# A hybrid trunk layer with experts: three weight sets, written-out passes, the PLE projection at the end and activation tables loaded by hand

**Profiler page.** How to read it: one execution, slowest core, us unless ns; L and a number is a source line. 1 busy time by engine, 2 the same in 40 slices (tenths; PEclk the granted TensorE clock), 3 DMA queues, 4 the chain that set the end, 5 groups by cost and what they waited for, 6 DMA issues and landing times.

```text
span 895.2 us, 11738 instructions
## 1 busy us (share of the span) xinstructions
PE 765.5 (86%) x4606; PEld 542.9 (61%) x4606; DVE 357.6 (40%) x652; ACT 297.1 (33%) x531; POOL 149.8 (17%) x191
## 2 busy tenths in 40 slices
PE   2999999998989899899999985998788787682794
PEld 2877778865677786778844553554454453341683
DVE  4433445374565665664411352212112121115565
ACT  5422234175663745644402211111001000004264
POOL 3000102242442413505000001121211211100000
PEclk9999999998999999999999986999899898896798
DMA  8232413110000000002292641799999999986001
GB/s 284 77 92 93 141 48 94 36 36 1 1 1 1 1 2 1 1 1 94 90 388 84 260 152 30 304 418 420 420 421 421 421 419 418 422 344 237 1 25 71
DMA packets 41005, 151.48 MB, mean 169 GB/s; under 512 B 5888, under 2 KB 19840, under 8 KB 28288
## 3 DMA queue, kind: packets, MB, share of 16 engines
q1 hardware_dynamic: 36352, 142.39, 40.8%
q0 software_dynamic: 4608, 8.46, 2.6%
HBM read 146.67 MB, written 12.62 MB: 178 GB/s over the span
## 4 chain that ended last, share of the span: by engine, by line
PE 52%; DMA 20%; DVE 12%; ACT 9%; issue 4%; SPq 1%; DVEq 0%; POOL 0%; POOLq 0%; ACTq 0%
DMA arena<-w_in 15%; PE psum L1458 10%; PE psum L1709 9%; PE psum L1611 6%; PE psum L1561 3%; PE psum L1454 3%; PE psum L1570 2%; PE psum L1674 2%; DMA arena<-gate_w_in 2%; ACT parts L838 1%; PE psum L1770 1%; PE psum L1517 1%; PE psum L1490 1%; DVE arena L1145 1%; PE psum L1726 1%
## 5 line engine op out<-in xcount | busy, mean ns | idle before, releaser
L1709 PE MATMUL psum<-arena 128*64 128x256 f32 x1024 | 130.8, 420 | 31.4 <-DMA arena<-w_in 30.5
L1709 PEld LDWEIGHTS psum<-arena 128*64 128x64 f32 x1024 | 81.6, 152 | 86.5 <-issue 36.5
L1458 PE MATMUL psum<-parts 128*128 128x512 f32 x528 | 124.6, 395 | 3.5 <-DVE parts L1110 2.1
L1458 PEld LDWEIGHTS psum<-parts 128*128 128x128 f32 x528 | 98.6, 188 | 28.5 <-issue 8.4
L723 POOL TENSOR_TENSOR arena<-arena 128x512 f32<-128x512 f32 x40 | 55.7, 1393 | 92.8 <-issue 69.6
L1307 DVE TENSOR_TENSOR arena<-psum,arena 128x256 f32<-128x256 f32 x16 | 6.8, 424 | 151.4 <-ACT arena L964 151.4
L964 ACT ACTIVATE arena<-psum 128x256 f32<-128x256 f32 x16 | 6.1, 383 | 182.0 <-PE psum L1709 182.0
L1726 PE MATMUL psum<-arena 128*64 128x512 f32 x256 | 58.5, 598 | 8.7 <-ACT arena L966 8.7
L1611 PE MATMUL psum<-arena 128*128 128x512 f32 x128 | 56.5, 593 | 2.5 <-DMA arena<-w_out_in 2.5
L1105 DVE TENSOR_TENSOR parts<-arena,parts 128x2048 fp32r<-128x2048 f32 x13 | 30.0, 2310 | 58.7 <-ACT parts L838 58.6
L1641 PE MATMUL psum<-arena 128*128 128x128 f32 x192 | 29.7, 303 | 27.3 <-DVE arena L1357 20.1
(11 more groups left out here) (267 smaller groups left out, 1226.1 us busy)
## 6 DMA issues: line engine op xcount, KB each, us to landing
arena<-w_in SPq DMA_DIRECT2D x64, 1024.0 KB, 15.7
arena<-w2e_in SPq DMA_DIRECT2D x32, 1024.0 KB, 19.6
arena<-w_in_in SPq DMA_DIRECT2D x13, 1024.0 KB, 5.6
arena<-w_out_in SPq DMA_DIRECT2D x2, 2048.0 KB, 8.0
arena<-gate_w_in SPq DMA_DIRECT2D x1, 4096.0 KB, 17.0
arena<-y_rows SPq DMA_DIRECT2D x8, 512.0 KB, 6.7
arena<-x_in SPq DMA_DIRECT2D x4, 512.0 KB, 5.2
arena<-bias_in SPq DMA_DIRECT2D x8, 256.0 KB, 2.7
```

Of the source, the lines that this page charges most:

```text
L1458: ins = pe.matmul(zb, w[:, n % 2, k, c:c + P], h[:, k, :], start=first, stop=last)
L1709: ins = pe.matmul(bank(2 + s)[64 * e:64 * e + 64, w * DE:(w + 1) * DE], x_slot_t[s][:, k, 64 * e:64 * e + 64], (w1_sb, w3_sb)[w][s][:, e, ...
```

**Starting point.**

| what | value |
|---|---|
| time, median of 3 runs | 894.98 us (894.32 to 896.06) |
| profiled execution: its own time, and the span | 896.99 us, 895.2 us |
| busy PE / DVE / ACT / POOL | 765.5 / 357.6 / 297.1 / 149.8 us |
| DMA from 627 to 783 us | 418 to 422 GB/s |
| pair's weights; all of the kernel's traffic | 6 x 1024 KB; 151.48 MB |
| gather, scatter of a pair's rows: issue to landing | 9.4 us, 8.1 us (median of 16) |
| PE clock granted, mean; lowest stretches | 0.946; 0.66 (540 to 560 us), 0.51 (820 to 840 us) |
| table load of ScalarE | 1.283 us |
| split of the gate's weights on VectorE (L1347) | 814.13 to 823.03 us |

**Computes.**

```python
h = h + concat(y_rwkv, y_att) @ w_out                          # 512 x 1024
t = rms_norm(h, norm_ffn_w)
g = argmax(softmax(t @ wg + bg))                               # 1 of 4 groups
top_v, top_i = top_k(softmax((t @ we + be)[group g]), 2)       # 2 of its 8 experts
combine = p_g * top_v / sum(top_v)
for e in experts:                                              # 32, D_EXPERT = 256
    hid = silu(t @ w1[e]) * (t @ w3[e]) * combine[:, e]
    h  += hid @ w2[e]
gate = sigmoid(rms_norm(h, norm_ple_w) @ ple_gate_w + ple_gate_b)
h = h + gate * (p @ ple_proj_w)                                # p: 512 x 256
return rms_norm(h, final_norm_w)
```

**Patch.** Pair i takes weight set i % 3. The third set lies where `n_feat`, the scaled tokens and the PLE tiles lay, so pair 2 is loaded after the output projection, and the PLE loads, its products and its tiles move behind the pairs. The passes are written out instead of looped, so slot numbers are read in place and GpSimd copies none. The first gathers stand ahead of the branch; the count of overflowing tokens is formed earlier. The combine weight is no longer multiplied into the gathered rows, but goes into the Silu's scale and the product behind it. The gate's weights are loaded in four parts after the up products of pair 14, and split by rows of 1024, scaled by the norm weight; two parts are split between pairs 14 and 15. ScalarE's tables are loaded by explicit instructions, each ahead of the wait before its function. Square sums go to PSUM in the routing stage. The diff, cut to its core:

```diff
...
+        NSET = 3
+        w1_sb = [grid(b, 2, KD, DE) for b in (0, 104, 152)]
+        w3_sb = [grid(b, 2, KD, DE) for b in (16, 120, 168)]
+        w2_sb = [grid(b, 2, KE, D) for b in (32, 136, 60)]
+        x_slot = [grid(184, XW), grid(184 + XW / 256, XW)]
+        x_slot_t = [grid(192.125, KD, P), grid(196.125, KD, P)]
+        y_slot = [grid(76, D), grid(200.125, D)]
+        hid = [grid(204.25, DE), grid(205.25, DE)]
+        hid_t = [grid(206.25, KE, P), grid(48 + (K_LEVEL + 512) / 256, KE, P)]
...
+        gate_w = grid(152, KD, D)
...
-            sp.wait_ge(op_mm, 2 * NT)
-            sp.dma_start(ple_wp, a["ple_wp"].rearrange("(p k) n -> p k n", k=KE)).then_inc(ple_in, 16)
-            sp.dma_start(ple_p, a["p"].rearrange("(n p) f -> p n f", p=P)).then_inc(ple_in, 16)
-            sp.dma_start(gate_b, a["gate_b"].to_broadcast([P, D])).then_inc(ple_in, 16)
-            sp.dma_start(final_w, a["final_w"].to_broadcast([P, D])).then_inc(ple_in, 16)
+            load_up(1)
+            load_down(1)
             for t in range(NT):
                 sp.wait_ge(h_ready, 2 * t + 2)
                 sp.dma_start(token_rows[t * P:(t + 1) * P, 0:D], h_res[:, t, :]).then_inc(rows_out, 16)
+            sp.wait_ge(op_mm, 2 * NT)
+            load_up(2)
             sp.wait_ge(rs2_ready, 2)
             sp.dma_start(token_rows.rearrange("(n p) d -> p n d", p=P)[:, :, D:XW], rs2_wide).then_inc(rows_out, 16)
-
-            def expert_pass(it, last=False):
-
-                for s in range(2):
-                    if not last:
-                        sp.wait_ge(up_mm, it * 2 + s + 1)
-                        expert_loads(s, it * 2 + 2 + s, ("w1", "w3"))
-                        sp.wait_ge(down_mm, it * 4 + 2 * s + 2)
-                        expert_loads(s, it * 2 + 2 + s, ("w2e",))
-                    elif s == 0:
-                        sp.wait_ge(down_mm, 2 * NPAIR - 2)
-                        sp.dma_start(gate_w, a["gate_w"].rearrange("(p k) n -> p k n", k=KD)).then_inc(gate_w_in, 16)
-
-            with sp.Fori(0, NPAIR // 2 - 1) as it:
-                expert_pass(it)
-            expert_pass(NPAIR // 2 - 1, last=True)
+            load_down(2)
+
+            for i in range(NPAIR - NSET):
+                sp.wait_ge(up_mm, i + 1)
+                load_up(i + NSET)
+                sp.wait_ge(down_mm, 2 * i + 2)
+                load_down(i + NSET)
+            sp.wait_ge(up_mm, NPAIR - 1)
+            for q in range(KD // 2):
+                sp.dma_start(gate_w[:, 2 * q:2 * q + 2, :], a["gate_w"].rearrange("(p k) n -> p k n", k=KD)[:, 2 * q:2 * q + 2, :]).then_inc(gate_w_in[q], 16)
+            sp.wait_ge(down_mm, 2 * NPAIR - 2)
+            sp.dma_start(ple_wp, a["ple_wp"].rearrange("(p k) n -> p k n", k=KE)).then_inc(ple_in, 16)
+            sp.dma_start(ple_p, a["p"].rearrange("(n p) f -> p n f", p=P)).then_inc(ple_in, 16)
+            sp.wait_ge(y_out[0], 16 * (NPAIR // 2))
+            sp.dma_start(gate_b, a["gate_b"].to_broadcast([P, D])).then_inc(rows_b_in, 16)
...
             sp.wait_ge(down_mm, 2 * NPAIR)
+            sp.wait_ge(gw_lo_ready, KD // 2)
             for s in range(2):
                 sp.wait_ge(y_out[s], 16 * (NPAIR // 2))
             for t in range(NT):
                 for x in range(2):
                     sp.dma_start(y_tok[:, t, x, :], y_rows[x * T + t * P:x * T + (t + 1) * P, :]).then_inc(y_tok_in[t], 16)
...
+            def gather(i):
+
+                pool.sem_inc(gather_go, 1)
+                pool.indirect_dma_start(x_slot[i % 2], None, token_rows, bass.IndirectOffsetOnAxis(ap=slot_tok[:, i:i + 1], axis=0),
+                                        bounds_check=T - 1, oob_is_err=False).then_inc(x_slot_in[i % 2], 16)
+
+            def scatter(i):
+
+                pool.wait_ge(y_lo, i + 1)
+                pool.wait_ge(y_hi, i + 1)
+                pool.sem_inc(gather_go, 1)
+                pool.indirect_dma_start(y_rows, bass.IndirectOffsetOnAxis(ap=slot_dest[:, i:i + 1], axis=0), y_slot[i % 2], None,
+                                        bounds_check=2 * T - 1, oob_is_err=False).then_inc(y_out[i % 2], 16)
+
+            pool.wait_ge(rows_out, 16 * (NT + 1))
+            pool.wait_ge(slot_tok_ready, 2)
+            for i in range(2):
+                gather(i)
...
+            for i in range(NPAIR):
+                if i + 2 < NPAIR:
+                    pool.wait_ge(hid_ready, i + 1)
+                    gather(i + 2)
+                scatter(i)
...
+            def table(functions):
+
+                act.preload_act_table_set(functions)
...
+                        table(LN)
                         act.wait_ge(ksum_ready, q + 1)
                         chain(act.activation(knorm, knorm, ACT.Ln))
+                        table(EXP)
...
+            def expert(i):
+
+                s = i % 2
+                act.wait_ge(up_mm, i + 1)
+                act.activation(hid[s], bank(2 + s)[:, 0:DE], ACT.Silu, scale=x_slot[s][:, D:D + 1]).then_inc(silu_ready, 1)
+                act.wait_ge(hid_mm, i + 1)
+                act.activation(hid_t[s], bank(4)[:, 0:2 * P].rearrange("p (k t) -> p k t", k=KE), ACT.Copy).then_inc(hidt_ready, 1)
+                act.wait_ge(down_mm, 2 * i + 1)
+                if i >= 2:
+                    act.wait_ge(y_out[s], 16 * (i // 2))
+                act.activation(y_slot[s][:, 0:512], bank(5), ACT.Copy).then_inc(y_lo, 1)
+
+            def gate_part(q):
+
+                act.wait_ge(gate_w_in[q], BIASES_IN + 16)
+                for k in (2 * q, 2 * q + 1):
+                    act.activation(gate_hi[k // (KD // 2)][:, k % (KD // 2), :], gate_w[:, k, :], ACT.Copy, scale=vec[:, V_PLE + k:V_PLE + k + 1]).then_inc(gw_hi_ready, 1)
+
+            for i in range(NPAIR):
+                expert(i)
+                if i == NPAIR - 2:
+                    gate_part(0)
+                    gate_part(1)
+            gate_part(2)
+            gate_part(3)
...
             for t in range(NT):
-                act.wait_ge(h_ready, 2 * NT + t + 1)
+                ple(PLE_BEFORE[t])
+                for g in range(2):
+                    act.wait_ge(nrow_mm, 2 * NT + 2 * t + g + 1)
+                    act.activation(n3_hi[:, t, 4 * g:4 * g + 4, :], bank(2 * (t % 2) + g).rearrange("p (k t) -> p k t", k=4), ACT.Copy).then_inc(n3_hi_ready, 1)
                 ins = square_sum(t, h_res[:, t, :], y_tok[:, t, 0, :], ss3)
-                act.wait_ge(n3_scaled, t + 1)
-                act.activation(n3_hi[:, t].rearrange("p k n -> p (k n)"), y_tok[:, t, 1, :], ACT.Copy).then_inc(n3_hi_ready, 1)
             chain(ins)
             root(ss3)
+            ple(PLE_BEFORE[NT])
             for t in range(NT):
+                table(SIGMOID)
                 for n in range(2):
                     half = slice(n * 512, (n + 1) * 512)
                     act.wait_ge(gate_pre, 2 * t + n + 1)
                     act.activation(gate[t % 2][:, half], gate[t % 2][:, half], ACT.Sigmoid).then_inc(gate_ready, 1)
+                table(SQRT)
...
-            dve.wait_ge(route_mm, 3)
+            dve.wait_ge(route_mm, 4)
             dve.tensor_scalar(slot_tok, bank(4)[:, NPAIR:2 * NPAIR], float(NO_ROW), None, ALU.add).then_inc(slot_tok_ready, 1)
             dve.tensor_scalar(slot_dest, bank(4)[:, 0:NPAIR], float(NO_ROW), None, ALU.add).then_inc(slot_tok_ready, 1)
+            dve.tensor_scalar(over_u, bank(5)[:, 0:1], 1.0 / (4 * P), None, ALU.mult).then_inc(routed, 1)
...
+                dve.scalar_tensor_tensor(out=hid[s], in0=bank(2 + s)[:, DE:2 * DE], scalar=x_slot[s][:, D:D + 1], in1=hid[s], op0=ALU.mult, op1=ALU.mult).then_inc(hid_ready, 1)
+                if i + 1 < NPAIR:
+                    expert_rows(i + 1)
...
-            ple(PLE_STEPS[0])
             pe.wait_ge(routed, CHOICES)
 
             pe.matmul(bank(5)[:, 0:NT * NE], const[:, K_TRI:K_TRI + P], hot_sum.rearrange("p n e -> p (n e)"), start=True, stop=False)
             pe.matmul(bank(5)[:, NE:NT * NE], const[:, K_ALL1:K_ALL1 + P], hot_before.rearrange("p n e -> p (n e)"), start=False, stop=True).then_inc(route_mm, 1)
-            ple(PLE_STEPS[1])
+            pe.wait_ge(over_counted, 1)
+            pe.matmul(bank(5)[:, 0:1], const[:, K_ALL1:K_ALL1 + P], over_rows, start=True, stop=True).then_inc(route_mm, 1)
...
+            def expert(i):
+
+                s, w = i % 2, i % NSET
+                pe.wait_ge(w13_in[w], 64 * (i // NSET + 1))
+                pe.wait_ge(xs_ready, i + 1)
+                if i >= 2:
+                    pe.wait_ge(hid_ready, i - 1)
+                for m, sb in enumerate((w1_sb, w3_sb)):
+                    for k in range(KD):
+                        for e in range(2):
+                            ins = pe.matmul(bank(2 + s)[64 * e:64 * e + 64, m * DE:(m + 1) * DE], x_slot_t[s][:, k, 64 * e:64 * e + 64],
+                                            sb[w][:, e, k, :], start=(k == 0), stop=(k == KD - 1))
+                ins.then_inc(up_mm, 1)
```

(193 more changed lines are left out.)

141 lines of the change are left out of this document (34 added, 107 removed).

**Estimate beforehand.** From 564 us on the weight stream was taken as the bound. Routing (12.5 us), one pair less streamed (16.8) and the gate load and tail gave about 31 less, 864 us; 1 us for collisions made 865, range 854 to 879.

**Outcome.** The kernel now needs 2.9% less time.

The changed kernel takes 869.15 us (median of 4, 867.1 to 873.14), the kernel before 895.52 us on the same chip: a ratio of 0.9705, 95% interval 0.966 to 0.9749. The profiled execution after has a span of 871.3 us (its own time 873.14 us, 4.0 us above the median), the one before 895.2 us.

The account below looks back on a forecast made before the run.

Parts of the forecast that it names:

- The stream as the bound: Expert pairs from the first release: weight stream bounds at 16.8 us a pair; loading pair 2 during routing takes 16.8 us off.
- TensorE's own pace: Expert pairs: TensorE alone needs 14.55 us a pair, less than the weight stream's 16.8 us.
- Routing: Before the first up products: projection gone and gathers ahead of the branch start them near 541 us, 12.5 us less.
- the gate's load off the path: End of the stream: the 17.01 us gate load no longer exposed, nor all of the 8.9 us split behind it.
- From the last pair to the gate product: Last pair done near 782 us, first gate product near 804; other gate parts and projection copies lie on this path.
- The tables: Tail from the first gate product, 60.2 us before: hidden square-root table loads save about 2 us.
- the PLE products: Tail: two products of the projection among the gate products add 1.5 us.
- The way to the other side: Gathers waiting for hid of the pair two ahead come 3 us late in 14 pairs: 42 us lost, 907 us; slower: 0.04.

**Why the prediction was right in size, and which of its terms were off.**

The forecast was 865 us, about 30 us less than before; the kernel took 869.2 us against 895.5, 26.4 us less. The main cause of the 26 us is that less of the weight stream is left when the experts start, and that they start sooner: in the traces 14.7 us and 11.8 us, of which 6.1 us are lost again at the end of the stream. With the weights of pair 2 loaded on the first release instead of in the routing stage, all else as changed, the kernel took 884.7 us instead of 869.2: 15.6 us, or 13.4 by the ratios to the kernel before. With the way to the first gather lengthened by 22.8 us it took 894.3 us, and the span grew by 22.4 us: the end follows the first release one for one.

- **The stream as the bound.** The forecast said that from the first release on the weights bound the kernel, at 16.8 us a pair, and took one such pair off. From that release to the last pair's up products the trace has 232.4 us before and 217.7 after, at 410 and 415 GB/s. So a pair less was worth 14.7 us, not 16.8. The 16.8 us hold a pair's gather and scatter too, and these stay; the weights alone, 6.29 MB at 415 GB/s, I estimate at 15.2 us. That the order reaches three pairs ahead is worth nothing: with two ahead and the same 14 pairs behind the release the stretch was 232.4 us and the time 882.7.
- **TensorE's own pace.** It was given as 14.55 us a pair; it is 12.63. The interval read for it held a product of the PLE projection (1.91 us) between two pairs. The stream stayed the slower of the two either way.
- **Routing.** 12.5 us were forecast, and 10.9 + 0.9 = 11.8 measured up to the first up products. Of that only 1.1 us in the trace is the branch: with the gathers put back behind it the kernel took 871.6 us, 0.9693 of the kernel before, where the changed kernel takes 0.9705 of it. The rest is, by elimination, the PLE projection that stood between the routing products; no run put it back.
- **The step that failed: the gate's load off the path, and the last pair.** The forecast took the load of the gate's weights out of the chain, had the last weights at 769 us, the last pair done near 782 and the first gate product near 804. It named the gate parts ahead of the last Silu as lying on the path, and gave them no price of their own. The last up products started at 767.16 us, but the down products ended at 789.24 and the gate product began at 812.15. From the start of its up products to the end of its down products the last pair took 22.1 us, where it took 12.7 before.
- **Where the last pair's 9.4 us went.** The Silu stood 4.4 us behind the gate's first parts on ScalarE, and the product behind it 1.0 us more behind their split on VectorE. The up products took 1.7 us and the down products 2.1 us longer, at granted clocks of 0.81 and, in the first half of the down products, 0.50. The load itself is still in the chain of waits, for 16.51 us from 759.25 on: the parts wait for it, and Silu for the parts. In four other runs, where the last up products took 7.13 us instead of 8.81, it landed 1.5 to 4.0 us behind them, and the stretch to the gate product was 44.8 to 45.6 us all the same. With all parts split behind pair 15 the pair took 14.5 us and the stretch 41.7, but the median, 869.6 us, did not move.
- **From the last pair to the gate product.** 22 us were forecast and 22.9 measured. The forecast had the other gate parts and the copies of the projection on this path, and they are: TensorE turns the first tile at 803.12 us, behind 8.85 us of projection products that wait for ScalarE's parts, a table load and copies. The load of y_rows, hidden before and now waited for by VectorE for 5.07 us, was not foreseen; it cost little here, as the sums behind it ended at 802.43 us, 0.7 us ahead of those products. From the last up products to the gate product the kernel lost 6.1 us in all (38.9 to 45.0), where the forecast expected about 4 us of gain.
- **The tables were undervalued.** The forecast gave them 2 us, in the tail alone. With automatic loads the kernel took 877.3 us. The traces put 3.8 us in the tail and 2.2 us in three rounds of the recurrence (172.4 us with automatic loads, 170.1 with loads by hand), where the Sigmoid's table no longer stands between two TensorE products. Those 2.2 us were in no term of the forecast, and they hid a part of what the last pair lost; that they did is luck. Other runs with loads by hand took 168.6 to 172.5 us for the rounds, so the share of the tables there is not settled better than 0 to 3.8 us. The tail took 60.2 us before and 63.0 with automatic tables, so the PLE products in it, and what else changed there, cost 2.7 us against the 1.5 forecast.
- **The way to the other side did not open.** Gathers that wait for the pair's hid were to come late under full DMA engines. They landed in at most 9.4 us, and TensorE waited for a gather only ahead of pair 0 (5.0 us).

The Trainium skill, ScalarE: Activation LUTs, What ACT_TABLE_LOAD costs, gives 1283 ns for a load and some 1380 ns of drain with it. The trace has the 1283 ns for every load; the drain it does not show here: with the automatic load the Sigmoid starts at 355.61 us, 0.02 us after the table that began at 354.31, and that load began 0.06 us after the product it waited for. The measurement decides, and each load that leaves the chain is counted as about 1.25 us.

**What to carry to other kernels.**

When a stage is bound by a stream of weights, ask of an extra buffer set what bytes it lets you load in an idle stage: here that was worth 14.7 us in the trace, and depth alone, with the DMA engines full, nothing. Ahead of such a stage, every microsecond until the first buffer was released moved the end by as much. Work taken out of that stretch can go to the end of the stream, but look there for what now shares an engine (split parts ahead of the last Silu, projection products ahead of the first turned tile) or a buffer (y_rows on the gate's weights). An engine's longest wait need not be what ends last: check the chain of waits before you blame it. An activation table loaded ahead of the wait can pay at each place where the function is between two products of the critical engine, also in stages that the rest of the change does not touch.

**What the runs showed of the hardware.**

SyncE itself is held up when many loads are ordered ahead. Its timeline in the changed kernel,

```profile
612.66 7.94 SPq L586 DMA_DIRECT2D arena<-w_in  x4
...
625.29 13.52 SPq L586 DMA_DIRECT2D arena<-w_in  x4
```

and in the kernel before:

```profile
605.63 1.81 SPq L585 DMA_DIRECT2D arena<-w_in  x4
...
637.00 1.80 SPq L585 DMA_DIRECT2D arena<-w_in  x4
```

A single issue took up to 7.5 us, against 1.4 at most before, and a load of w1 or w3 landed 24.9 us after its issue instead of 15.7 (medians). The number of pairs ordered ahead decides it: with pair 2 late and three ahead an issue took up to 7.7 us, with two ahead at most 1.2. The rate of the stream did not suffer, 415 and 416 GB/s in those two runs, so I read the chain's shares for SPq as waiting for the stream by another name.

In the traces of the two kernels the same 64 up products take 6.91 to 7.13 us where TensorE waited at most 1.7 us for weights, and 8.54 to 10.04 us after waits of 2.1 to 5.2 us; the first pair's, behind the routing stage, take 10.04 and 10.08. The mean granted clock from 640 to 767 us after the change is 0.91, which is a mean over the two levels, 1.2 and 2.4 GHz: from 783.5 to 787.3 us, shortly behind 6.4 us without work, it is 0.50, and from 798 to 803.1 us it is 1.00.

The work up to the last w_out load, the same code in six of these kernels, took anywhere from 436.9 to 441.6 us. A single profile cannot place a gain of 3 us in it. Single rounds do no better: the same three rounds took 168.6 to 172.5 us in these six.
